# A hybrid decoder layer on eight cores: the RWKV state steps and group norm of each unit issued beside the next unit's triangular solve

## What was changed

The state steps and the output of unit g move into the round of unit g+1. chain_at(0) becomes 20.6 (it was 11.8), the solve's stages stand 2.1 apart instead of 1.25, and the group norm moves from the first part of the next round to its end and the one after. The round still has 30 places for background work. In a state step the two 64x64 products with U (one for each head) become one 128x128 product on a U tile whose unused half GpSimd clears; the 64x64 products that fed the output and the state in each step are taken out and issued together beside the stages of the next solve (out_of_values, out_of_u, state_of_values), and the product with V joins the one with the identity (Y). The two heads' groups stand at almost the same place in each stage, so a round has nine groups of 64x64 products. The two low-rank products of 64 rows become products of 128 rows with zeros padded in. The rule that pushed other work behind the chain's places (behind) is gone. tok and SBK have two buffers now and the steps' vectors three, while AR's first half, BTt, KTt and VTt have one. The last unit's merge is planned 22 instead of 18 behind the last round.

The core of the diff (the sample units and the moved places of the other engines are left out):

```diff
@@ -271,32 +275,21 @@
 
 
 def stage_at(k):
-    return 3.4 + 1.25 * k
+    return 4.2 + 2.1 * k
 
 
 def chain_at(c):
-    return 11.8 + 1.8 * c
-
-
-LN_AT = 12.5
-OPEN = sorted([1.25, 1.3, 3.15, 3.2]
-              + [stage_at(k) + z for k, n in enumerate((2, 2, 1, 1, 0, 1)) for z in (0.95, 0.97)[:n]] + [11.0, 11.1, 11.2]
-              + [chain_at(c) + z for c in range(4) for z in (0.25, 0.45, 0.95, 1.3)])
-SPARE = [z for z in OPEN if z not in (11.1, 11.2, stage_at(0) + 0.97, stage_at(1) + 0.97, chain_at(1) + 0.45)]
-FREE = sorted([2.35, 3.5, 4.75] + [stage_at(k) + 1.37 for k in range(1, 6)] + [chain_at(c) + z for c in range(4) for z in (0.32, 0.96)])
+    return 20.6 + 2.8 * c
+
+
+LN_AT = 16.9
+OPEN = [round(0.3 + 0.66 * q, 2) for q in range(30)]
+SPARE = [z for q, z in enumerate(OPEN) if q % 6 != 3]
+FREE = [3.35, 5.25, 5.9, 7.5, 9.4, 10.6, 12.5, 16.8, 18.9, 19.5]
 
 
...
@@ -477,7 +470,7 @@
                 self.main(("mgS", ct, "cm"), 4)
 
     def merge_r(self, p):
-        ready = UNITS[LAST[p]].at + 20.0 + 18.0 if p < NP - 1 else T_END + 18.0
+        ready = UNITS[LAST[p]].at + 42.0
         while self.z < ready:
             if self.states and self.z >= self.states[0][0]:
                 self.put(("so",) + self.states.pop(0)[1:], 1)
...
@@ -958,11 +951,11 @@
         if g >= 1:
             E.wait_ge(S["dve_pr"], (g - 1, "t8"))
         else:
-            E.wait_ge(S["loraw"], 0)
-        mm(P[:, 0:n], K.loraW[0:64, j * 128:(j + 1) * 128], wd[0:64, c0:c0 + n]).then_inc(S["pe_pr"].up((g, "wd")), 1)
-        yield -3.6
-        E.wait_ge(S["pe_pr"], (g, "wd"))
-        mm(P[:, 256:256 + n], K.loraW[64:128, j * 128:(j + 1) * 128], wd[64:128, c0:c0 + n]).then_inc(S["pe_pr"].up((g, "wa")), 1)
+            E.wait_ge(S["loraw"], 1)
+            E.wait_ge(S["dve_set"], "end")
+        for a in range(2):
+            ins = mm(P[:, 256 * a:256 * a + n], K.loraW[:, a, j * 128:(j + 1) * 128], wd[:, c0:c0 + n])
+        ins.then_inc(S["pe_pr"].up((g, "wa")), 1)
         for part in range(2):
...
@@ -989,50 +982,84 @@
 
     HS = lambda h: slice(64 * h, 64 * h + 64)
 
+    def out_of_u(u, x):
+
+        g = u.g
+        if x == 1:
+            E.wait_ge(S["pe_sc"], (g, "Of"))
+            E.wait_ge(S["dve_sc"], (g, "u", 3))
+        else:
+            E.wait_ge(S["dve_sc"], (g, "u", 2))
+        for G in range(2):
+            cc = slice(G * 128 + 64 * x, G * 128 + 64 * x + 64)
+            for h in range(2):
+                ins = E.mm_open(ps[7][HS(h), cc], K.U[HS(x), G, HS(h)], K.SBK[u.par][HS(x), h, G, 0:64], False, True)
+        ins.then_inc(S["pe_sc"].up((g, "O", 3) if x else (g, "Of")), 1)
+
+    def state_of_values(u, x):
+
+        g, tok = u.g, K.tok[u.par]
+        for c in (1, 3) if x else (0, 1, 2, 3):
+            for h in range(2):
+                ins = E.mm_open(ps[6][HS(h), c * 128 + 64 * h:c * 128 + 64 * h + 64], tok[HS(x), c // 2, 2, HS(h)], tok[HS(x), c // 2, 3, HS(h)],
+                                x == 0 and c == 0, False)
+        ins.then_inc(S["pe_sc"].up((g, "kv", x)), 1)
+
+    def out_of_values(u, x):
+
+        g = u.g
+        for G in range(2):
+            cc = slice(G * 128 + 64 * x, G * 128 + 64 * x + 64)
+            for h in range(2):
+                ins = E.mm_open(ps[7][HS(h), cc], K.tok[u.par][HS(x), G, 3, HS(h)], K.SBK[u.par][HS(x), h, G, 128:192], x == 0 and G == 0, False)
+        ins.then_inc(S["pe_sc"].up((g, "ov", x)), 1)
+
     def scan_head(u):
         g, par, nG, NK = u.g, u.par, u.n // 128, 3 if u.sample else 6
-        AR, BT, KTt, VT = K.AR[par], K.BTt[par], K.KTt[par], K.VTt[par]
+        AR, SBK, XZY, tok = K.AR, K.SBK[par], K.XZY, K.tok[par]
         CH = lambda G, x: slice(G * 128 + 64 * x, G * 128 + 64 * x + 64)
-        S0, SH, S3 = ps[3], (ps[4], ps[5]), ps[6]
+        SH = (ps[4], ps[5])
         yield 0.0
         E.wait_ge(S["dve_pr"], (g, "A"))
         E.wait_ge(S["pool_pr"], (g, "K"))
         E.wait_ge(S["pool_pr"], (g, "R"))
         E.wait_ge(S["dve_pr"], (g, "B"))
         if g >= 1:
-            E.wait_ge(S["dve_sc"], (g - 1, "end"))
             E.wait_ge(S["act_sc"], (g - 1, "wt", 1))
-        T0 = S0[:, :].bitcast(BF16)
+        T0 = SH[0][:, :].bitcast(BF16)
         for G in range(nG):
-            for q, src in enumerate((AR[:, 0, :], BT, KTt, VT)):
+            for q, src in enumerate((AR[:, 0, :], K.BTt, K.KTt, K.VTt)):
                 ins = tr(T0[:, G * 512 + q * 128:G * 512 + (q + 1) * 128], src[:, G * 128:(G + 1) * 128], K.identb[:])
         ins.then_inc(S["pe_sc"].up((g, "tr")), 1)
+        yield 1.1
+        E.wait_ge(S["act_sc"], (g, "tok"))
+        if g >= 1 and not K.units[g - 1].sample:
+            if g >= 2:
+                E.wait_ge(S["dve_po"], (g - 2, "c"))
+            out_of_values(K.units[g - 1], 0)
         for G in range(nG):
             for x in range(2):
-                for h in range(2):
-                    o, rhs = SH[h][HS(x), G * 256:G * 256 + 256], AR[HS(h), :, CH(G, x)]
-                    mm(o[:, 0:128], BT[HS(h), CH(G, x)], rhs)
-                    ins = mm(o[:, 128:256], KTt[HS(h), CH(G, x)], rhs)
+                for h in (1, 0):
+                    o, rhs = SH[h][HS(x), G * 256:G * 256 + 256], AR[HS(h), 0:u.tri + 2:u.tri + 1, CH(G, x)]
+                    mm(o[:, 0:128], K.BTt[HS(h), CH(G, x)], rhs)
+                    ins = mm(o[:, 128:256], K.KTt[HS(h), CH(G, x)], rhs)
                     if G == nG - 1 and x == 1:
                         ins.then_inc(S["pe_sc"].up((g, "s2", h)), 1)
-        for h in range(2):
-            yield 2.3 + 0.7 * h
+        if g >= 1 and not K.units[g - 1].sample:
+            E.wait_ge(S["pe_sc"], (g - 1, "ov", 0))
+            out_of_values(K.units[g - 1], 1)
+        for h in (1, 0):
+            yield 3.1 if h else 3.12
             E.wait_ge(S["dve_sc"], (g, "sk", h))
             for G in range(nG):
                 for x in range(2):
-                    ins = mm(SH[h][HS(x), G * 64:G * 64 + 64], K.SBK[HS(x), h, G, 0:64], K.i64b[HS(x), :])
+                    o = SH[h][HS(x), G * 128:G * 128 + 128]
+                    mm(o[:, 0:64], XZY[HS(x), 2 * h + G, 0:64], K.i64b[HS(x), :])
+                    ins = mm(o[:, 64:128], SBK[HS(x), h, G, 64:128], tok[HS(x), G, 3, HS(h)])
             ins.then_inc(S["pe_sc"].up((g, "y", h)), 1)
-        yield 3.1
-        E.wait_ge(S["act_sc"], (g, "tok"))
-        for h in range(2):
-            for G in range(nG):
-                for x in range(2):
-                    q = 2 * h + G
-                    ins = mm(S3[HS(x), q * 64:q * 64 + 64], K.SBK[HS(x), h, G, 128:192], K.tok[HS(x), G, 3, HS(h)])
-        ins.then_inc(S["pe_sc"].up((g, "lv")), 1)
         for k in range(NK):
-            for h in range(2):
-                yield stage_at(k) + 0.6 * h
+            for h in (1, 0):
+                yield stage_at(k) + 0.02 * (1 - h)
                 if k == 0:
                     E.wait_ge(S["act_sc"], (g, "y", h))
                 else:
...
@@ -1044,63 +1071,61 @@
                 for G in range(nG):
                     for x in range(2):
                         q, o = 2 * h + G, SH[h][HS(x), G * 192:G * 192 + 192]
-                        X = K.SBK[HS(x), h, G, 0:64] if k == 0 else K.XZY[HS(x), q, 0:64]
-                        Y = K.XZY[HS(x), q, 128:192]
+                        X, Y = XZY[HS(x), q, 0:64], XZY[HS(x), q, 128:192]
                         if k == 0:
                             mm(o[:, 0:64], Y, X)
                         elif k < NK - 2:
-                            mm(o[:, 0:128], Y, K.XZY[HS(x), q, 0:128])
+                            mm(o[:, 0:128], Y, XZY[HS(x), q, 0:128])
                         else:
-                            ins = mm(o[:, 64:128], Y, K.XZY[HS(x), q, 64:128])
+                            ins = mm(o[:, 64:128], Y, XZY[HS(x), q, 64:128])
                         if k < NK - 1:
                             ins = mm(o[:, 128:192], X, Y)
                 ins.then_inc(S["pe_sc"].up((g, "x", k, h)), 1)
-        yield stage_at(NK) + 0.5
+            if not u.sample and g >= 1 and not K.units[g - 1].sample and k in (3, 4):
+                out_of_u(K.units[g - 1], k - 3)
+            if not u.sample and k == 5:
+                if g >= 1:
+                    E.wait_ge(S["dve_sc"], (g - 1, "end"))
+                state_of_values(u, 0)
+        if u.sample:
+            for x in range(2):
+                yield 11.52 + 2.1 * x
+                out_of_u(K.units[g - 1], x)
+        yield stage_at(NK) + 0.2
+        E.wait_ge(S["dve_sc"], (g, "z", NK - 1, 1))
         E.wait_ge(S["dve_sc"], (g, "z", NK - 1, 0))
-        E.wait_ge(S["dve_sc"], (g, "z", NK - 1, 1))
...
     def scan(u):
         g, par, j = u.g, u.par, u.j
-        AR, M0 = K.AR[par], K.M0[j % 2]
-        S0, MB, O = ps[3], (ps[6], ps[5]), ps[7]
+        R, M0, tok = K.AR[:, 1 + u.tri, :], K.M0[j % 2], K.tok[par]
+        C, MB, O = ps[3], ps[6], ps[7]
         open_ = E.mm_open
         yield from scan_head(u)
```

(217 more changed lines are left out.)

312 lines of the change are left out of this document (150 added, 162 removed).

## The program it belongs to

```python
# h = x + W_out( sum_i sigmoid(m_i(xn)) * (y_i @ W_branch_i) ), xn = RMSNorm(x)
def _wkv_step(S, inp):                       # S: [value, key] 64x64 per head, 16 heads
    r, w, k, v, kk, a = inp
    sa = jnp.einsum('bhvk,bhk->bhv', S, kk)
    S = (S * w[:, :, None, :] - sa[..., None] * (kk * a)[:, :, None, :]
         + v[..., None] * k[:, :, None, :])
    o = jnp.einsum('bhvk,bhk->bhv', S, r)
    return S, o

def _rwkv7(p, prev_row, wkv_state, ...):
    ps = pf + mu * (prev - pf)               # token shift
    r, k, v, wd, ad = split(ps)              # wd, ad: two low-rank inputs of 64
    decay = exp(-exp(-softplus(-(w0 + tanh(wd) @ w_up)) - 0.5))
    a = sigmoid(a0 + ad @ a_up)
    kk = normalised k * k_k;  k = k * (1 + (a - 1) * k_a)
    s_final, o = lax.scan(_wkv_step, wkv_state, (r, decay, k, v, kk, a))
    o = (o - mean) * rsqrt(var + GN_EPS) * ln_g + ln_b      # group norm per head
    o = o + sum(r * k * r_k) * v
    return o, ...

def _layer(x, ...):
    proj = rmsnorm(x) @ w_in                 # 1024 -> 13440 columns
    y_conv = B * conv3(C * h) * silu(g_conv)
    y_rwkv = _rwkv7(...) * silu(g_rwkv)
    y_mem  = softmax(q K_mem^T / sqrt(d)) V_mem * silu(g_mem)
    merged = sum(sigmoid(m_i) * (y_i @ w_branch[i]))
    return x + merged @ w_out, ...
```

## Baseline

| | value |
|---|---|
| median of 3 runs | 2267.88 us (2267.45 to 2268.05) |
| the profiled execution's own time | 2265.32 us |
| its span on the slowest core | 2264.1 us |
| spans of the 8 cores | 2251.3 to 2264.2 us |
| granted TensorE clock, by core | 0.921 to 0.928 |
| TensorE matmul busy | 1926.3 us (85%), 21771 instructions |
| VectorE busy | 1394.4 us (62%) |
| ScalarE busy | 1223.1 us (54%) |
| GpSimd busy | 824.0 us (36%) |
| chain that ended last | PE 63%, ACT 11%, DVE 10%, issue 7%, DMA 5%, POOL 4% |

### Profiler output for the unedited kernel

The page is one execution under the profiler, slowest core; times in us unless marked ns, Lnnn a source line. Parts: engine busy times, 40 slices in busy tenths (PEclk is TensorE's granted clock), DMA queues, the critical chain, the costliest instruction groups (busy, mean ns, idle before and its releaser), DMA issues.

```text
span 2264.1 us, 56869 instructions; the slowest of 8 cores (2251.3 to 2264.2 us)
## 1 busy us (share of the span) xinstructions
PE 1926.3 (85%) x21771; PEld 1104.5 (49%) x21771; DVE 1394.4 (62%) x3839; ACT 1223.1 (54%) x3103; POOL 824.0 (36%) x1626
## 2 busy tenths in 40 slices
PE   2897888789998997799888888788988898889986
PEld 1464444565544463345444454444444555445554
DVE  2664666555667665566666575665666766655654
ACT  3454555675555555566545555555555556545551
POOL 1342333443344432343343332243343342444421
PEclk8998999768999998899999998898998899989998
DMA  8368345995555547445453647444644545554463
GB/s 168 57 119 155 60 62 91 152 152 86 94 89 91 85 76 160 65 78 83 78 94 65 131 78 141 78 72 74 111 70 74 105 78 95 96 98 79 76 101 103
DMA packets 100019, 216.19 MB, mean 95 GB/s; under 512 B 43145, under 2 KB 45346, under 8 KB 99718
## 3 DMA queue, kind: packets, MB, share of 16 engines
q0 software_dynamic: 50320, 168.05, 45.6%
q1 hardware_dynamic: 49430, 44.49, 8.5%
HBM read 364.69 MB, written 15.86 MB: 168 GB/s over the span
## 4 chain that ended last, share of the span: by engine, by line
PE 63%; ACT 11%; DVE 10%; issue 7%; DMA 5%; POOL 4%; DVEq 0%; SPq 0%; ACTq 0%; POOLq 0%
PE ps L189 58%; PE ps L195 4%; DVE s_dense L215 2%; ACT L198 2%; ACT s_dense L198 2%; ACT s_XZY L201 1%; ACT s_R L198 1%; PE ps L192 1%; DVE s_xt L215 1%; ACT s_WT L201 1%; DMA s_dense<-rdd 1%; DMA mv<-s_dense 1%; DVE s_XZY L212 1%; ACT s_xnb L198 1%; DMA s_ring<-wall 1%
## 5 line engine op out<-in xcount | busy, mean ns | idle before, releaser
L189 PE MATMUL ps<-s_xnT,s_ring 128*128 128x256 bf16 (+1 forms) x4384 | 935.1, 351 | 34.7 <-DVE s_dense L215 21.7
L189 PEld LDWEIGHTS ps<-s_xnT,s_ring 128*128 128x128 bf16 x4384 | 390.0, 103 | 256.4 <-issue 54.5
L201 ACT CAST s_XZY<-ps 128x256 bf16<-128x256 f32 (+2 forms) x816 | 255.9, 335 | 258.6 <-PE ps L189 257.2
L231 POOL DMA_DIRECT2D s_ring<-wall x288 | 166.3, 578 | 582.7 <-PE ps L189 558.4
L212 DVE TENSOR_TENSOR s_XZY<-ps,s_XZY 128x128 bf16<-128x128 f32 (+1 forms) x672 | 175.2, 284 | 146.5 <-ACT s_XZY L201 113.1
L189 PE MATMUL ps<-s_XZY 64*64 64x64 bf16 (+1 forms) x4704 | 185.2, 210 | 86.6 <-DVE s_XZY L212 44.8
L198 ACT ACT_TABLE_LOAD x147 | 188.6, 1283 | 118.0 <-PE ps L189 94.0
L189 PEld LDWEIGHTS ps<-s_XZY 64*64 64x64 bf16 x4704 | 130.2, 111 | 214.7 <-DVE s_XZY L212 145.6
L198 ACT ACTIVATE s_dense<-ps 128x512 f32<-128x512 f32 (+3 forms) x208 | 116.5, 565 | 133.6 <-PE ps L189 119.4
L215 DVE SCALAR_TENSOR_TENSOR s_dense<-s_dense,ps 128x512 f32<-128x512 f32 (+1 forms) x168 | 109.9, 654 | 120.6 <-ACT s_dense L198 79.7
L212 DVE TENSOR_TENSOR s_U<-ps,s_kn 64x128 bf16<-64x128 f32 x256 | 73.6, 287 | 163.7 <-PE ps L192 161.5
(11 more groups left out here) (257 smaller groups left out, 4239.3 us busy)
## 6 DMA issues: line engine op xcount, KB each, us to landing
s_ring<-wall POOLq DMA_DIRECT2D x288, 512.0 KB, 6.0
s_xt<-xall SPq DMA_DIRECT2D x34, 512.0 KB, 9.4
y<-s_xt SPq DMA_DIRECT2D x17, 512.0 KB, 3.9
s_R<-ck POOLq DMA_DIRECT2D x16, 512.0 KB, 8.2
s_R<-cv POOLq DMA_DIRECT2D x8, 512.0 KB, 9.5
s_dense<-cv POOLq DMA_DIRECT2D x8, 512.0 KB, 10.4
s_dense<-rdd SPq DMA_DIRECT2D x16, 256.0 KB, 6.9
s_R<-swkv SPq DMA_DIRECT2D x16, 256.0 KB, 5.6
```

The lines of the kernel that those rows point to most:

```text
L189: return self.put(self.e.matmul(out, lhsT, rhs, start=start, stop=stop))
L201: return self.put(self.e.copy(out=out, in_=in_))
L231: return self.e.dma_start(out=out, in_=in_)
```

## Measured

The kernel now needs 2.8% more time.

The changed kernel takes 2335.12 us (median of four; 2326.51 to 2368.7), against 2267.97 us before; the ratio is 1.0276 (95% interval 1.0248 to 1.0304), so about 63 us are lost. That is outside the forecast range of 2095 to 2240 us, on the other side. Ratios leave out the executions in which the cores of one die ran at a lower clock (here the one of 2368.7 us, and one of 2363.36 us before), while medians include them. The profiled execution spans 2334.8 us on its slowest core, at a granted clock of 0.924 (before: 2264.1 us at 0.925), so the clock explains nothing.

A forecast was written before the change was run, and what follows sets the result against it. The prediction took TensorE's stream to set the pace. Cheaper state steps (-64 us), shorter waits (-70) and +30 for the later end and new VectorE waits summed to -104 us: 2164 us, within 2095 to 2240 us.

The forecast's parts named there:

- That TensorE's stream sets the pace: In packed rounds TensorE issues almost back to back, 26 to 28 us a round, so product costs and waits between groups count.
- The cost of the state steps: Eight small products leave each state step for the solve: 0.3 us saved a step, 1.0 us x 64 units = 64 us.
- The waits: On TensorE: last solve copy (38.5 us) nearly vanishes, solve results (46.1) and U (18.6) fall about half; 70 us saved.
- new waits on VectorE: VectorE must serve state steps and solve stages at once, which gives back about 20 us.
- The strongest way to the other side: VectorE and ScalarE's fixed order makes parts wait in turn, over 1 us in each of 72 rounds; about 2320 us; slower 0.11.
- The later end: The last unit ends later, which gives back some 10 us.

## Review

### Why the prediction was wrong

The forecast was 2164 us, and the change made the kernel 2.8% slower, 2335 us.

**That TensorE's stream sets the pace: right before, wrong after.** Before the change TensorE was 85% busy, and in eight rounds at full clock (16 to 23 of 72) it worked 207.4 of 225.2 us. After it, it worked 194.4 of 228.6 us, with the same number of products at the same granted clock of 0.99. There the round is set by what TensorE waits for.

**The cost of the state steps, forecast at 64 us saved: right in kind, too small.** The small products of each state step were to go cheaper beside the solve (the stages that invert the triangular matrix). What a step puts between two dense products fell from 0.62 us to 0.06 us of the stream, and a stage that took up four of its products rose from 0.47 to 0.52 us. TensorE's busy time fell by 13.0 us in these eight rounds and by 124.5 us in all, the low-rank products and the joined groups, which had been left out of the sum, included.

**The waits, forecast at 70 us saved: the step that failed.** TensorE's idle time did not fall but rose by 195 us, from 337.8 to 533.0 us. The forecast took the wait of 38.5 us for ScalarE's last copies of the solve (WT, which the first state step reads) as gone, because the state steps that had waited for it start a third of a round later. It did not look at what else waits for these copies: the next unit's transposes write into the PSUM bank (TensorE's output memory) that they read, and a round being 20 units of planned time, they stand 3.2 units behind the solve. Nor did it follow where the group norm's logarithm and exponential went in ScalarE's order. The wait for WT became 110.1 us, in 55 of the rounds. The two other waits that were to fall by half, for the solve's own results and for U, rose from 46.1 to 50.1 us and from 18.6 to 53.7 us.

**The main cause** of the loss is that block of ScalarE: the group norm's logarithm and exponential with their table loads (a load changes the set of functions that ScalarE can evaluate). Two table loads of 1.28 us, the logarithm of 0.42 us and the exponential of 0.41 us, 3.4 us together, moved from the first half of the state steps (12.5 to 13 units into the round), where ScalarE had idle time, to the end of the solve (17 units), on the path from one unit to the next. In ScalarE's order the WT copies come right behind them:

```profile
638.34 1.28 ACT L198 ACT_TABLE_LOAD   x1
639.64 0.47 ACT L198 ACTIVATE s_ta<-ps,s_hv 128x256 f32<-128x256 f32 x1
640.01 0.41 ACT L198 ACTIVATE s_m<-s_m 128x256 f32<-128x256 f32 x1
640.32 0.42 ACT L201 CAST s_WT<-ps 128x128 bf16<-128x128 f32 x2
```

With the logarithm and exponential replaced by squares, which take as long but leave only 29 of the 147 table loads, the changed kernel takes 0.984 of the time of the kernel before, 99 us less than with them; the wait for WT falls to 18.7 us. The kernel before gains only 24 us by the same replacement. The 75 us between the two are more than the whole loss of 63 us. In the kernel before, putting the block ahead of the WT copies, with nothing else changed, made it 5.75% slower, a part of it at a lower granted clock (0.90), and the wait for WT rose from 38.5 to 137.7 us. And in the changed kernel the block moved 4.3 units later, with the two VectorE steps that need it moved behind the first update of the state, brought the ratio from 1.0276 to 1.0091 with nothing left out. To put only the WT copies ahead of the block did not help (ratio 1.0377): the waits moved to the tanh and the copy that then stood behind it, 57 and 54 us.

The Trainium skill, "ScalarE: Activation LUTs", section "Table sets: the hidden batching unit", says to batch activations by table set. The trace agrees that loads go by the set: before, one load of 1.28 us stood ahead of the pair and one behind it; after, with a tanh between logarithm and exponential, the exponential ran behind the tanh without a third load, so it is again two a round and 147 in all. What the change altered is only where they stand.

**Where the saved 124 us went otherwise.** Without the table loads in either kernel the change would be worth 0.5% (0.984 against 0.9894), 12 us, which the intervals of 0.005 and 0.004 on either side do not tell from nothing, though TensorE's stream is 124 us shorter. A part of the rest stands in waits that the change brought and that no run here took away: for U 18.6 to 53.7 us, for the gate 2.0 to 46.3 us, for the state's update at every second step (M0, L215) 6.8 to 35.2 us. All three are for VectorE, and all three stayed (53.6, 46.3, 38.1 us) without the table loads. The forecast allowed 20 us for "new waits on VectorE", and these three grew by 108 us (35.1 + 44.3 + 28.4). That they come from steps and stages standing beside each other in VectorE's order is argued from the timeline; it was not tried.

**The strongest way to the other side,** engines in a fixed order waiting for each other in turn, over 1 us in each of 72 rounds beyond what is saved and 2320 us in all, was named, with 0.11 as the chance of a slower kernel. It is the kind of thing that came, but it did not name the table loads, and its sum is off: 72 us beyond what is saved would be 2340 us.

**The later end,** forecast at 10 us, was not what mattered: the first transposes of the last unit stood 65.3 us late, out of 70.7 us for the span, so only 5.4 us were lost behind it.

**What stays open.** Where the loss shows is not spread evenly. Six rounds at the borders between the tiles of 512 tokens (24 to 26 and 41 to 43) take, before and after:

```profile
809.80:903.32 93.52, 79.90 (x921) 48.02 (x920) 59.09 (x165) 53.14 (x132) 30.20 (x63) 0.95 0.65 128
1318.45:1411.92 93.47, 78.34 (x868) 45.52 (x866) 57.82 (x154) 54.53 (x150) 25.80 (x55) 0.91 0.61 120
```

```profile
813.46:928.31 114.85, 77.53 (x923) 47.76 (x924) 62.95 (x171) 56.37 (x141) 31.11 (x67) 0.88 0.57 102
1334.44:1454.26 119.82, 77.02 (x867) 46.46 (x865) 63.03 (x160) 56.33 (x156) 26.84 (x58) 0.83 0.46 91
```

That is 21.3 and 26.4 us more, 47.7 of the 65.3 us by which the last unit is late, and these two borders cost 35 to 45 us on each of the other seven cores too. Without the table loads in either kernel they still cost 24.6 and 23.3 us more, so this part is not the block's: the block's 75 us lie in the other rounds, against what the shorter stream saves there. At the borders a row's norm stands 6.6 units behind its load, and ScalarE waits for the row, 15 us once. To place it a round later took these waits away and left 9.1 and 12.4 us of the borders' loss, but won nothing in the end (ratio 1.027); the same closeness alone in the kernel before cost about 25 us, on two executions. Why the rounds behind the borders gave it back is not settled.

### What to carry to other kernels

When two dependent parts are set beside each other, list for every engine what its order puts ahead of the hand-over (here the copy out of the bank that the next unit writes), and price that whole block, table loads with it; a wait that "vanishes" at one reader can go to the next user of the same bank, as it did here. Take ScalarE's and VectorE's timelines of one round into the forecast, not only TensorE's, once the saving there is larger than TensorE's idle time. A block that hinders is tested by taking it out in both kernels, since moving one instruction ahead of it only renamed the wait here. And compare the two traces round by round before the cause is looked for: an average over all rounds hides what a few of them lose.
